# Output projection, down projection and two norms turned channel-first in an encoder layer on eight cores

**Profile.** How to read it: one execution, slowest core, us unless ns; L and a number is a source line. 1 busy time by engine, 2 the same in 40 slices (tenths; PEclk the granted TensorE clock), 3 DMA queues, 4 the chain that set the end, 5 groups by cost and what they waited for, 6 DMA issues and landing times.

```text
span 1571.6 us, 23894 instructions; the slowest of 8 cores (1553.9 to 1571.6 us)
## 1 busy us (share of the span) xinstructions
PE 1490.8 (95%) x9595; PEld 847.8 (54%) x9595; DVE 690.0 (44%) x939; ACT 454.4 (29%) x710; POOL 67.4 (4%) x95
## 2 busy tenths in 40 slices
PE   5599999999989998999999999999999999999986
PEld 2244444466665444666664466665456665446632
DVE  2148377644635127344443234444234444223456
ACT  3236441377874016222220022221002222002222
POOL 1112020000000000000000000000000000000000
PEclk9699999999999998999999999999999999999998
DMA  8866515200029723324324543342453524355213
GB/s 215 154 107 187 128 34 116 54 2 1 1 55 276 127 49 61 80 54 84 65 43 79 107 87 76 58 78 47 88 108 59 102 41 78 59 100 100 55 53 161
DMA packets 37360, 134.75 MB, mean 86 GB/s; under 512 B 3202, under 2 KB 8323, under 8 KB 34819
## 3 DMA queue, kind: packets, MB, share of 16 engines
q0 software_dynamic: 23568, 90.44, 31.4%
q1 hardware_dynamic: 13396, 41.75, 8.1%
q10 hardware_dynamic: 288, 1.05, 0.3%
HBM read 215.28 MB, written 8.39 MB: 142 GB/s over the span
## 4 chain that ended last, share of the span: by engine, by line
PE 89%; DMA 4%; DVE 2%; issue 2%; ACT 1%; SPq 1%; DVEq 0%; ACTq 0%
PE psum L209 88%; DMA arena<-xT_own 3%; PE psum L213 1%; ACT arena L225 1%; DVE arena L234 1%; DMA arena<-xT_oth 1%; DVE arena L231 1%; SPq L253 1%; DVE arena L238 0%; DVE arena L245 0%; ACT L225 0%; DVE arena L250 0%; DVEq L1162 0%; ACTq L1162 0%; SPq L1162 0%
## 5 line engine op out<-in xcount | busy, mean ns | idle before, releaser
L209 PE MATMUL psum<-arena 128*128 128x344 bf16 (+4 forms) x9209 | 1474.5, 320 | 59.2 <-DVE arena L238 21.1
L209 PEld LDWEIGHTS psum<-arena 128*128 128x128 bf16 (+1 forms) x9209 | 824.8, 98 | 688.4 <-issue 97.2
L234 DVE SCALAR_TENSOR_TENSOR arena<-psum,arena 128x1026 f32<-128x1026 f32 (+2 forms) x216 | 250.5, 1166 | 360.0 <-ACT arena L225 339.4
L225 ACT ACTIVATE arena<-psum,arena 128x1026 f32<-128x1026 f32 (+4 forms) x128 | 132.8, 1041 | 766.7 <-PE psum L209 756.2
L231 DVE TENSOR_TENSOR arena<-psum,arena 128x512 f32<-128x512 f32 (+5 forms) x249 | 165.2, 668 | 281.3 <-PE psum L209 266.1
L225 ACT ACTIVATE arena<-psum 128x1024 bf16<-128x1024 f32 (+7 forms) x280 | 183.4, 689 | 124.6 <-PE psum L209 71.1
L225 ACT ACTIVATE arena<-arena 128x1024 f32<-128x1024 f32 (+7 forms) x162 | 132.5, 825 | 217.5 <-DVE arena L231 117.8
L231 DVE TENSOR_TENSOR arena<-arena 128x256 f32<-128x256 f32 (+5 forms) x213 | 139.2, 688 | 18.5 <-DVE arena L234 8.0
L238 DVE TENSOR_SCALAR arena<-arena 128x1024 bf16<-128x1024 f32 (+4 forms) x44 | 29.8, 698 | 73.8 <-DMA arena<-xT_own 54.4
L234 DVE SCALAR_TENSOR_TENSOR arena<-arena 128x512 bf16<-128x512 f32 (+4 forms) x34 | 51.3, 1509 | 3.8 <-DVE arena L245 0.5
L250 DVE CAST arena<-psum 128x512 bf16<-128x512 f32 (+1 forms) x37 | 26.0, 709 | 40.4 <-PE psum L209 39.1
(11 more groups left out here) (21 smaller groups left out, 23.9 us busy)
## 6 DMA issues: line engine op xcount, KB each, us to landing
arena<-wup POOLq DMA_DIRECT2D x22, 2048.0 KB, 12.7
arena<-wdn POOLq DMA_DIRECT2D x12, 1536.0 KB, 10.4
arena<-win POOLq DMA_DIRECT2D x4, 2048.0 KB, 20.1
arena<-xT_oth SPq DMA_DIRECT2D x16, 512.0 KB, 4.7
arena<-wout POOLq DMA_DIRECT2D x4, 2048.0 KB, 16.0
arena<-x_loc SPq DMA_DIRECT2D x8, 1024.0 KB, 15.5
y<-arena SPq DMA_DIRECT2D x8, 1024.0 KB, 3.9
arena<-xT_own SPq DMA_DIRECT2D x14, 513.0 KB, 13.6
```

The lines of the kernel that those rows point to most:

```text
L209: return S_.op("pe", lambda e: e.matmul(out, lhsT, rhs, start=start, stop=stop, skip_group_check=skip), reads, writes)
L225: return S_.op("act", lambda e: e.activation(out, in_, func, **kw), reads, writes)
L234: return dve(lambda e: e.scalar_tensor_tensor(out, in0, scalar, in1, op0, op1), reads, writes)
```

**Old kernel.**

| | before |
|---|---|
| time, median of 3 runs (lowest to highest) | 1602.23 us (1568.54 to 1640.15) |
| profiled execution: time; span of its slowest core | 1573.17 us; 1571.6 us |
| spans of the eight cores | 1553.9 to 1571.6 us |
| TensorE matmul busy, share of the span | 1490.8 us, 95% |
| VectorE; ScalarE; GpSimd busy | 690.0 us, 44%; 454.4 us, 29%; 67.4 us, 4% |
| chain that ended last | PE 89%, DMA 4%, DVE 2%, issue 2%, ACT 1% |
| mean granted TensorE clock of the eight cores | 0.978 to 0.986 |
| last product of the final norm on VectorE (timeline) | starts at 1564.99 us, 2.35 us long |

**Computes.**

```python
u = rmsnorm(x, norm1_g)
q, k, v, f = split(u @ w_in)                      # 1024 | 256 | 256 | 1024
a_out = rmsnorm(attention(rope(rmsnorm(q)), rope(rmsnorm(k)), v), attn_out_g)
f_out = rmsnorm(fourier(f) @ w_fmix, fourier_out_g)
h = x + concat(a_out, f_out) @ w_out              # 2048 -> 2048
u2 = rmsnorm(h, norm2_g)
up = dwconv3(u2 @ w_up) + conv_b                  # 2048 -> 11264
gate, val = split(up)
h = h + (silu(gate) * val) @ w_down               # 5632 -> 2048
y = rmsnorm(h, final_g)
```

**Change tried.** The output projection and the down projection take 128x128 blocks of the weights as the stationary operand and the tokens as the moving one, so `h` lies channel-first from the output projection on (`hT`: 16 chunks of 128 channels, 1026 token columns). The halo is column 0 of it. The sums of squares over channels are taken by squares on ScalarE, sums over the 16 chunks on VectorE (second norm) or GpSimd (final norm), and one matmul with a matrix of ones. The product of the norms is taken per chunk with the gain as a scalar per partition. x is loaded and y is stored channel-first.

```diff
-        h_sb = A.alloc("h", R_F, 65536, F32, "p (t d) -> p t d", d=2048)
-        for t in range(8):
-            dma("sp", h_sb[:, t, :], x_d[t * 128:(t + 1) * 128, :], [], [("h", t, q) for q in range(4)], f"hx{t}")
+        hT = A.alloc("h", R_F, 16 * 4104, F32, "p (k t) -> p k t", t=1026)
+        PW = [(0, 344), (344, 342), (686, 339)]
+        for dc in range(16):
+            dma("sp", hT[:, dc, :], x_d[:, dc * NOWN:(dc + 1) * NOWN], [], hkeys(dc, 0, NOWN),
+                f"hx{dc}")
...
-            pend.append(lambda: transposes16(u2_tm[b], [("u2_tm", b)], rows, 4 + 2 * (t % 2), evict))
-            for fc in range(16):
-                mm(ps(bank)[:rows, :], mixT[:, fc, t * 128:t * 128 + rows], w[:, fc, :], fc == 0, fc == 15,
-                   [("mixT", fc // 8, t), wkey], [("ps", bank)])
-            hv = htile(t)[:rows, cbk * 512:(cbk + 1) * 512]
-            tt(hv, ps(bank)[:rows, :], hv, ALU.add, [("ps", bank), ("h", t, cbk)], [("h", t, cbk)])
+        def wout_tile0(t, w):
+            c0, n = (1 + t * 128, 128) if t else (0, 129)
+            for i in range(4):
...
+                for fc in range(16):
+                    mm(ps(b, n, off), w[:, fc, i * 128:(i + 1) * 128], mixT[:, fc, c0:c0 + n],
+                       fc == 0, fc == 15, [("wsl", 2)] + mixkeys(fc, c0, n), [("ps", b)])
...
+        def wout_unit(dc, wi, w, wkey):
+            c0, n = PW[wi]
+            i = dc % 4
+            b = wacc[0] % 4
+            wacc[0] += 1
+            for fc in range(16):
+                mm(ps(b, n), w[:, fc, i * 128:(i + 1) * 128], mixT[:, fc, c0:c0 + n], fc == 0, fc == 15,
+                   [wkey] + mixkeys(fc, c0, n), [("ps", b)])
+            hv = hT[:, dc, c0:c0 + n]
+            hk = hkeys(dc, c0, n)
+            tt(hv, ps(b, n), hv, ALU.add, [("ps", b)] + hk, hk)
+
+        def stat_unit(dc, wi):
...
+            act(sqf[i][:, 0:n], hv, AF.Square, hkeys(dc, c0, n), [("sqf", i)])
+            tt(acc[:, c0:c0 + n], acc[:, c0:c0 + n], sqf[i][:, 0:n], ALU.add, [("acc", wi), ("sqf", i)], [("acc", wi)])
+
+        def rowscale(wi, bank):
+            c0, n = PW[wi]
+            dve(lambda e: e.tensor_copy(accb[:, 0:n], acc[:, c0:c0 + n]), [("acc", wi)], [("accb", 0)])
+            mm(ps(bank, n), ones, accb[:, 0:n], True, True, [("ones", 0), ("accb", 0)], [("ps", bank)])
+            act(rT[:, c0:c0 + n], ps(bank, n), AF.Sqrt, [("ps", bank), ("epsc", 0)], [("rT", wi)],
+                bias=epsc, scale=1.0 / D)
+            recip(rT[:, c0:c0 + n], rT[:, c0:c0 + n], [("rT", wi)], [("rT", wi)])
+
+        def u2_part(wi, k):
+            c0, n = PW[wi]
+            stt(u2T[:, k, c0:c0 + n], hT[:, k, c0:c0 + n], g2T[:, k:k + 1], rT[:, c0:c0 + n], ALU.mult, ALU.mult,
+                hkeys(k, c0, n) + [("g2T", 0), ("rT", wi)], [("u2T", wi)])
...
+        for cbk, w, wkey in blocks:
+            for wi in range(3):
+                for dc in range(4 * cbk, 4 * cbk + 4):
+                    wout_unit(dc, wi, w, wkey)
+                    if backlog:
+                        stat_unit(*backlog.pop(0))
+                    stat_unit(dc, wi)
+                    for fn_ in todo[:4]:
+                        fn_()
+                    del todo[:4]
                 if cbk == 3:
...
+                    rowscale(wi, 6 + wi % 2)
+                    todo += [lambda wi=wi, k=k: u2_part(wi, k) for k in range(16)]
...
+        for fn_ in todo:
+            fn_()
...
+                    for dc in range(4 * q, 4 * q + 4):
+                        for t0 in (0, 512):
+                            bank = 6 + dacc[0] % 2
+                            dacc[0] += 1
+                            down_mms(ps(bank), bank, w, dc, cbase, nch, t0, 512, si)
+                            hv = hT[:, dc, 1 + t0:513 + t0]
+                            hk = hkeys(dc, 1 + t0, 512)
+                            tt(hv, ps(bank), hv, ALU.add, [("ps", bank)] + hk, hk)
+                return
...
+            def y_part(dc, t0, n, r, rk, eng="dve"):
+                hv = hT[:, dc, 1 + t0:1 + t0 + n]
+                hk = hkeys(dc, 1 + t0, n)
+                if eng == "pool":
+                    act(hv, hv, AF.Copy, hk + [("gFT", 0)], hk, scale=gFT[:, dc:dc + 1])
+                    S_.op("pool", lambda e: e.tensor_tensor(hv, hv, r[:, 0:n], ALU.mult), hk + [rk], hk)
+                else:
+                    stt(hv, hv, gFT[:, dc:dc + 1], r[:, 0:n], ALU.mult, ALU.mult, hk + [("gFT", 0), rk], hk)
+                if dc % 2 == 1:
+                    yput(dc - 1, dc + 1, t0, n, hkeys(dc - 1, 1 + t0, n) + hk)
+
+            def r_of(bank, n, r, rk):
+                act(r[:, 0:n], ps(bank, n), AF.Sqrt, [("ps", bank), ("epsc", 0)], [rk], bias=epsc, scale=1.0 / D)
+                recip(r[:, 0:n], r[:, 0:n], [rk], [rk])
+
+            for wv, (t0, n) in enumerate(((0, 480), (480, 416))):
+                ac = (accd, accd2)[wv]
+                for dc in range(16):
...
+                    down_mms(ps(bank, n), bank, w3, dc, cbase, nch, t0, n, si)
...
+                    tt(hv, ps(bank, n), hv, ALU.add, [("ps", bank)] + hk, hk)
...
+                        act(sqd[i][:, 0:n], hv, AF.Square, hk, [("sqd", i)])
+                        S_.op("pool", lambda e, ac=ac, i=i, n=n: e.tensor_tensor(ac[:, 0:n], ac[:, 0:n], sqd[i][:, 0:n], ALU.add),
+                              [("accd", wv), ("sqd", i)], [("accd", wv)])
+                    if todo:
+                        todo.pop(0)()
+
+                def fin(wv=wv, t0=t0, n=n, ac=ac):
+                    dve(lambda e: e.tensor_copy(accdb[:, 0:n], ac[:, 0:n]), [("accd", wv)], [("accdb", 0)])
+                    mm(ps(wv, n), ones, accdb[:, 0:n], True, True, [("ones", 0), ("accdb", 0)], [("ps", wv)])
+                    r_of(wv, n, rd[wv], ("rd", wv))
...
+                if wv == 0:
+                    todo.append(lambda: None)
+                    todo.append(lambda: None)
+                    todo.append(fin)
+                    todo += [lambda dc=dc: y_part(dc, 0, 480, rd[0], ("rd", 0)) for dc in range(0, 12)]
+                    rest = [lambda dc=dc: y_part(dc, 0, 480, rd[0], ("rd", 0)) for dc in range(12, 16)]
+            t0, n = 896, 128
+            pool_dc = (4, 5, 8, 9, 12, 13)
+            parts = [fin] + [lambda dc=dc: y_part(dc, 480, 416, rd[1], ("rd", 1), "pool" if dc in pool_dc else "dve")
+                             for dc in range(16)]
+            for fn_ in rest:
+                fn_()
+            for gi in range(4):
...
+                    down_mms(ps(bank, 128, i * 128), bank, w3, dc, cbase, nch, t0, n, si)
...
+                tt(hv, ps(bank).rearrange("p (d t) -> p d t", t=128), hv, ALU.add, [("ps", bank)] + hk, hk)
+                act(sqb[gi % 2].rearrange("p (d t) -> p d t", t=128), hv, AF.Square, hk, [("sqb", gi % 2)])
...
+                for fn_ in parts[(0, 1, 7, 12)[gi]:(1, 7, 12, 17)[gi]]:
+                    fn_()
...
+            r_of(2, 128, rd[0], ("rd", 0))
+            for a in (0, 8):
...
+                tt(hT[:, a:a + 8, 1 + t0:1 + t0 + n], hg[:, a:a + 8, :],
+                   rd[0][:, 0:128].unsqueeze(1).to_broadcast([128, 8, 128]), ALU.mult,
+                   [("hg", dc) for dc in range(a, a + 8)] + [("rd", 0)], hk)
+                yput(a, a + 8, t0, n, hk)
```

More of the change, by code:

```diff
@@ L322, in build_program @@
         dve(lambda e: e.memset(onec, 1.0), [], [("onec", 0)])
+        dve(lambda e: e.memset(ones, 1.0), [], [("ones", 0)])
         dve(lambda e: e.memset(epsc, EPS), [], [("epsc", 0)])
@@ L903, in build_program @@
         outp = {}
+        outc = [0]
+        OT = [1, 2, 3, 4, 5, 6, 7, 8, 0]
+        fnb = {t: i % 3 for i, t in enumerate(OT)}
         def out_norm(t):
@@ L981, in wout_tile, with hkeys @@
-        def wout_tile(cbk, t, w, wkey, b0, nbank):
-            rows = 128 if t < 8 else 1
-            bank = b0 + wacc[0] % nbank
+        hT = A.alloc("h", R_F, 16 * 4104, F32, "p (k t) -> p k t", t=1026)
+        PW = [(0, 344), (344, 342), (686, 339)]
+        SEG = [(0, 344), (344, 137), (481, 205), (686, 211), (897, 128)]
+        def hkeys(dc, c0, n):
+            return [("h", dc, w) for w, (a, m) in enumerate(SEG) if c0 < a + m and a < c0 + n]
+        for dc in range(16):
+            dma("sp", hT[:, dc, :], x_d[:, dc * NOWN:(dc + 1) * NOWN], [], hkeys(dc, 0, NOWN),
+                f"hx{dc}")
@@ new lines, in mixkeys @@
+        def mixkeys(fc, c0, n):
+            ks = [("mixT", fc // 8, 8)] if c0 == 0 else []
+            return ks + [("mixT", fc // 8, t) for t in range(8) if c0 < 129 + t * 128 and 1 + t * 128 < c0 + n]
+        def wout_tile0(t, w):
+            c0, n = (1 + t * 128, 128) if t else (0, 129)
+            for i in range(4):
+                if t:
+                    b, off = 4 + wacc[0] % 2, i * 128
+                else:
+                    b, off = 4 + i // 2, (i % 2) * 129
+                for fc in range(16):
+                    mm(ps(b, n, off), w[:, fc, i * 128:(i + 1) * 128], mixT[:, fc, c0:c0 + n],
```

(83 more changed lines are left out.)

188 lines of the change are left out of this document (74 added, 114 removed).

**Forecast.** The prediction took TensorE to bound the kernel (95% busy, 89% of the chain of waits). Its terms summed as 29 - 16 - 1.5 - 3 = 8 us off 1570, so 1562 us, range 1538 to 1592.

**Outcome.** New time over old: 1.0163, so slower.

The kernel became slower: 1596.02 us in the median, and 1.0163 times the time of before (95% interval 1.0149 to 1.0177), some 25 us. The profiled execution took 1596.47 us, with a span of 1594.9 us on its slowest core.

What follows compares the result with a forecast made beforehand.

Steps and rivals of the forecast that it cites:

- The savings on TensorE: Halo tiles, second norm's transposes and TensorE's wait for norms before the first up matmul go: together 29 us.
- the halo tiles: In the output projection, the one-row halo token costs a full tile in four column blocks; as one moving column, 13.8 us go.
- the transposes: Second norm's transposes go: six sets of 16 at about 0.9 us, 5.4 us ahead of the last wait.
- the wait at the end of the second norm: From the end of the halo matmuls to the first up matmul, 9.8 us, TensorE mostly waits for norms; this goes.
- the first block's 128-column matmuls: The 128-column matmuls of the first output block cost some 1.5 us more.
- The mechanism: In the last output block, wide reciprocals, sums and products fill VectorE; the ones-matmul stands behind them in TensorE's order: 16 us back.
- its strongest way to be wrong: VectorE's backlog and GpSimd's sums hold TensorE longer at every window and the end: 1604 us; slower by over 2% 0.08.
- one term: TensorE waits about 2, 6 and 6 us at the second norm's three windows, 2 in the first up matmuls: 16 us.
- some 15 us: VectorE's work per window of the last output block: evictions, sums, 16 products and a reciprocal, against about 9.2 us of matmuls.
- The second term that failed: Last down block: eight stalls go, 5 us, but wide reciprocals and a VectorE-bound end cost about 8; 3 us slower.
- eight stalls of 0.62 us: In the last down block each token tile takes 7.69 us with a 0.62 us stall; those eight go, 5 us.
- an end that VectorE bounds: End of the last down block: about 18 us of work against 7 of matmuls; with two wide reciprocals, about 8 us.

**Why the prediction was wrong.**

Forecast were 1562 us, 8 us less than before; measured were 1596 us, 1.6% more. The main cause of the measured outcome is the work of the two channel-first norms, which stands in VectorE's order ahead of TensorE's next matmuls. With the second norm's statistics and row factors left out (its products moved to ScalarE) the kernel took 1558 us, 36.4 us less in the stretch of that norm; with the final norm left out the last down block fell from 86.4 to 62.4 us. The channel-first matmuls themselves are hardly slower: without norm work between them they ran without a gap, and the up and down projections between the two norms took 671.2 us before and after.

The savings on TensorE were right. The prediction took 29 us for the halo tiles, the transposes and the wait at the end of the second norm, and 1.5 us back for the first block's 128-column matmuls, 27.5 us net. With the second norm left out, the stretch from the table load behind the attention to the first down matmul was 23.0 us shorter than before, and nearly all of the missing 4.5 us lie in the first output block, which is told last here: outside it 25.2 us went, where 25.6 were forecast.

The mechanism was right too: reciprocals wide, products per chunk, and a ones-matmul (the matmul that sums the squares over the channels) that stands in TensorE's order behind VectorE's queue. The prediction even named the outcome as its strongest way to be wrong, VectorE's backlog holding TensorE longer at every window of some 340 tokens, at 1604 us. What failed first is the size of one term: "TensorE waits about 2, 6 and 6 us at the three windows and 2 in the first up matmuls: 16 us back". Measured were waits of 2.5, 11.3, 10.5 and 3.4 us, 27.7 us, and about 9 us more because the granted clock fell over the waits (0.62 and 0.66 in the mean over the two long ones) and the matmuls behind them ran partly at 1.2 GHz. Together that is the 36.4 us that went with the norm's work, instead of 16. The clock had no term in the prediction.

Three things made the window longer, 22.5 us from one ones-matmul to the next, where the prediction had "some 15 us" of VectorE work (its own terms add up to 13.8):
- A product was priced at 0.45 us, by scaling a row of 2048 elements (2.35 us). A short operation also pays its fixed part: 575 ns by the record, 0.65 us from one to the next. (575 ns for 344 elements and 2351 ns for 2048 are 1.04 ns per element and some 0.22 us fixed.) Over 16 products the 0.2 us that were missing are 3.2 us per window. When the product was made 0.17 us cheaper by dropping the row factor, 8.8 us went, one for one over 48 products. The Trainium skill, VectorE: DVE Perf Modes, section "The TRN2 errata — SBUF-src ops pay a fixed extra latency per instruction", gives (N + 151) / 0.96 ns for an f32 tensor-tensor add; for 344 elements that is 516 ns, an estimate from its formula, and the 515 ns of the sums in this trace agree with it; the product is another operation and took longer.
- VectorE's order holds waits of its own: 0.74 us for ScalarE's square in each of four rounds, 3 us per window, which were priced at nothing.
- The work doesn't overlap at the seam. Behind the ones-matmul VectorE needs the first unit's eviction (the sum of a finished block of matmuls into `hT`) before it may go on with products, and that came 4.4 us after the ones-matmul; TensorE needs VectorE's whole queue before the next ones-matmul, so the two take turns. This also shows in the reciprocals, which were priced about right (2.6 us forecast, 2.30 measured): leaving all three out of the second norm freed only 2.6 us of their 6.9, since VectorE then waited 4.6 and 5.1 us for the first eviction instead of 1.1 and 1.6 us, and TensorE's two long waits stayed at 11.6 and 10.6 us.

It was the amount of work and not its order: with all products put behind the three reciprocals, the waits at the ones-matmuls fell under 3 us each and came back in front of the up matmuls, and that stretch got 4.5 us longer.

The second term that failed is the last block: forecast 3 us slower, it became 14.6 us slower. The prediction took 5 us off for eight stalls of 0.62 us and put 8 us on for two wide reciprocals and an end that VectorE bounds. The stalls did go, but the trace of before has six of them, 3.8 us. In their place came 13.9 us of waits, and the matmuls between them took 5.5 us more than the 56.0 us of the block without the norm, a part of them at a lower clock (0.72 over the 5.7 us behind the wait of 4.11 us). By the timeline, two groups of tokens (480 and 416) hand over through a cast, a ones-matmul, a root and a reciprocal of 2.75 to 3.15 us in VectorE's order, ahead of the evictions that free TensorE's two banks, and the last 128 tokens wait behind products of those groups. Leaving out the reciprocals freed 4.4 us of the last block; leaving out GpSimd's sums changed it by 2.1 us, which isn't clear of the 2.6 us by which the block moves without any change. How the rest of the 24 us that the final norm costs divides between the products and ScalarE's queue at the end stays open.

The first output block was forecast about 2 us shorter, without its halo tile, and was 2.2 us longer (medians over the cores, 53.4 us before and 55.6 us after from the table load to the second block's first matmul). The change pulled a set of attention transposes ahead of its first tile; with them put back behind it, the block took 53.7 us. The prediction gave the order of that loop no price.

**What to carry to other kernels.**

Turning a layout so that TensorE runs fewer columns moves the norm from one number per row to one number per column, and every reciprocal, sum and product grows from a few elements to hundreds; price that work per window of matmuls with its fixed cost per operation and with the waits inside the engine's own order, and compare it with the matmul time of the same window. Where it doesn't fit, expect a change of order to move TensorE's wait and not to remove it, as it did here. And count a wait of TensorE more than once: here 27.7 us of waiting cost some 9 us more in matmuls at the lower clock.

**What the runs showed of the hardware.**

The reciprocal on VectorE costs about 6.2 ns per element at these widths: 954 ns for 128 and 3152 ns for 480, so 2198 ns for 352 more. A product of two f32 tensors with a scalar per partition slows from 0.71 us to 1.05 us in the mean for 128x480 while GpSimd adds f32 tensors of 128x416, and is back at 0.71 us when those sums are left out. Making the product a tensor-scalar operation took it from 0.65 to 0.48 us, one to the next, and not to the half: at 344 elements a part of it doesn't depend on the length (0.22 us by the records of 344 and 2048 elements, and 0.08 us from one record to the next). The Trainium skill, VectorE: DVE Perf Modes, section "The perf-mode tier table (the rule you actually need)", gives f32 tensor-scalar twice the rate of f32 tensor-tensor. The 0.17 us saved agree with that: half of 344 elements at 1.04 ns are 0.18 us. TensorE's clock fell around a wait of 2.5 us as well as of 11 us: the matmuls of the first window, behind a wait of 2.54 us, got a granted clock of 0.85 in the mean.
